# Sliding attention in eleven steps a block, scalings behind the inverse's first blocks, and other paces for gates and finishing

**Profiler page.** One profiled execution on the slowest core, in us unless ns is written; L12 is line 12 of the kernel. 1 busy time (PEld: TensorE's weight loads), 2 busy tenths in 40 slices (PEclk: granted clock), 3 DMA queues, 4 the chain that ended last, 5 costly groups with the idle time before them and its releaser, 6 DMA issues.

```text
span 2769.2 us, 49410 instructions
## 1 busy us (share of the span) xinstructions
PE 2616.1 (94%) x21556; PEld 2283.3 (82%) x21556; DVE 1410.2 (51%) x2153; ACT 1024.6 (37%) x1530; POOL 319.8 (12%) x312
## 2 busy tenths in 40 slices
PE   7998877999997899999989999999998999999998
PEld 5678876777766677889989999997766888999997
DVE  5756646544454556356563346356555445533443
ACT  4333345332344245244332235245333333422333
POOL 2210002200000011023110001024201002100001
PEclk9999999999998999999999999999999999999999
DMA  5222121222331324322223334322254333333332
GB/s 163 70 85 81 38 54 47 61 64 70 99 99 47 94 73 135 93 82 74 73 63 91 92 93 137 93 77 77 77 153 129 99 92 110 99 90 93 94 92 74
DMA packets 424688, 244.11 MB, mean 88 GB/s; under 512 B 11542, under 2 KB 416397, under 8 KB 423952
## 3 DMA queue, kind: packets, MB, share of 16 engines
q1 hardware_dynamic: 424472, 240.95, 30.0%
HBM read 220.85 MB, written 21.10 MB: 87 GB/s over the span
## 4 chain that ended last, share of the span: by engine, by line
PE 82%; DVE 7%; ACT 5%; issue 2%; DMA 2%; POOL 1%; SPq 0%; POOLq 0%; ACTq 0%; DVEq 0%
PE ps L596 71%; PE ps L1273 1%; DVE w_lo L520 1%; ACT w_hi L514 1%; ACT window_b_scores L1837 1%; PE ps L2489 1%; PE ps L1811 1%; PE ps L1803 1%; PE ps L2505 1%; PE ps L2504 1%; PE ps L2508 1%; ACT window_a_scores L1837 0%; PE ps L1366 0%; DMA ds_states<-state_dn 0%; PE ps L1344 0%
## 5 line engine op out<-in xcount | busy, mean ns | idle before, releaser
L514 ACT ACTIVATE w_hi<-w_raw 128x1024 fp32r<-128x1024 f32 x384 | 406.3, 1059 | 1197.4 <-PE ps L596 1174.1
L596 PE MATMUL ps<-act_hi,w_hi 128*128 128x260 f32 (+1 forms) x2688 | 751.0, 334 | 48.8 <-DVE w_lo L520 43.6
L596 PE MATMUL ps<-act_hi,w_lo 128*128 128x260 f32 (+1 forms) x2688 | 724.4, 324 | 0.0
L596 PE MATMUL ps<-act_lo,w_hi 128*128 128x260 f32 (+1 forms) x2688 | 722.6, 323 | 0.0
L520 DVE TENSOR_TENSOR w_lo<-w_raw,w_hi 128x1024 fp32r<-128x1024 f32 x384 | 477.8, 1244 | 162.3 <-ACT w_hi L514 161.9
L596 PEld LDWEIGHTS ps<-act_hi,w_hi 128*128 128x128 f32 x2688 | 450.9, 191 | 113.4 <-DVE w_lo L520 46.8
L596 PEld LDWEIGHTS ps<-act_hi,w_lo 128*128 128x128 f32 x2688 | 451.6, 191 | 41.7
L596 PEld LDWEIGHTS ps<-act_lo,w_hi 128*128 128x128 f32 x2688 | 451.5, 191 | 36.7 <-issue 1.2
L825 DVE TENSOR_TENSOR x<-x,ps 128x512 f32<-128x512 f32 (+1 forms) x160 | 110.4, 690 | 355.9 <-PE ps L596 355.7
L596 PE MATMUL ps<-op_hi_a,w_hi 128*128 128x512 f32 x640 | 266.3, 416 | 16.2 <-DVE w_lo L520 12.7
L596 PE MATMUL ps<-op_hi_b,w_hi 128*128 128x260 f32 x1280 | 260.5, 285 | 0.0
(11 more groups left out here) (565 smaller groups left out, 2554.4 us busy)
## 6 DMA issues: line engine op xcount, KB each, us to landing
w_raw<-mlp_w_up SPq DMA_DIRECT2D x128, 512.0 KB, 4.1
w_raw<-mlp_w_down SPq DMA_DIRECT2D x128, 512.0 KB, 3.8
w_raw<-gla_w_in SPq DMA_DIRECT2D x48, 512.0 KB, 3.8
w_raw<-even_w_in SPq DMA_DIRECT2D x44, 512.0 KB, 3.8
w_raw<-even_w_out SPq DMA_DIRECT2D x16, 512.0 KB, 4.1
w_raw<-gla_w_out SPq DMA_DIRECT2D x16, 512.0 KB, 3.8
x_store_b<-x SPq DMA_DIRECT2D x2, 2080.0 KB, 10.2
x<-x_store_b SPq DMA_DIRECT2D x2, 2080.0 KB, 8.4
```

What stands on the lines that cost most here:

```text
L514: c.nc.scalar.activation(c.w_hi[:, slot], c.w_raw[:, slot], ACT.Copy).then_inc(c.hi_done, 1)
L596: last = t.matmul(c.ps[:, bank + i, 0:half.width], w[:, slot, k, :], x[:, k, half.cols(i)], start=(k == 0 and n == 0), stop=(k == KT - 1 a ...
```

**Timings so far.**

- median of three runs: 2769.57 us (2767.54 to 2772.33)
- the profiled execution: 2770.91 us, span 2769.2 us
- TensorE products busy: 2616.1 us, 94% of the span
- VectorE busy: 1410.2 us, 51%
- ScalarE busy: 1024.6 us, 37%
- chain of work that ended last: PE 82%, DVE 7%, ACT 5%, issue 2%, DMA 2%

**Computes.**

```python
def even_mixer(h, start, S0, conv_buf, k_past, v_past, w_in, ...):
    proj = h @ w_in
    qkv, z, a, b, q_sw, k_sw, v_sw = _split(proj, ...)
    conv, new_buf = causal_conv(qkv, conv_buf, conv_w)
    qd, kd, vd = ...                                  # silu, l2norm of q and k
    o_dn, S = gated_delta_chunked(qd, kd, vd, g, beta, S0)
    o_dn = rmsnorm(o_dn, dn_norm) * silu(z)
    o_sw, new_k, new_v = swa_attention(q_sw, k_sw, v_sw, k_past, v_past, sinks, start)
    return concatenate([o_dn, o_sw], -1) @ w_out, ...

def swa_attention(...):                               # window 128, 8 heads of 64, 2 kv heads
    s = einsum(q, k) * SW_HD ** -0.5 - slopes * rel
    s = where(valid, s, -inf)
    m = maximum(max(s, -1), sink)
    p = exp(s - m)
    p = p / (sum(p, -1) + exp(sink - m))
    return einsum(p, v)

def gated_delta_chunked(...):                         # per chunk, per head
    M = (k * beta) @ k.T * decay * tri_strict
    T = inverse(eye + M)
    v_new = T @ (v * beta) - T @ (k * beta * exp(G)) @ S
    o = (q * exp(G)) @ S + attn @ v_new
    S = S * exp(g_last) + (k * exp(g_last - G)).T @ v_new
# each layer: x += mixer(rmsnorm(x)); x += square(relu(rmsnorm(x) @ up)) @ down
# layer 0 has even_mixer, layer 1 gated linear attention (GLA)
```

**Patch.** The sliding window's block goes from four steps to eleven on all engines: VectorE masks four heads, then four heads, then takes the maximum, then (three steps later) the sums and the scaling in two halves of four heads; ScalarE's exponentials, TensorE's transposes and ScalarE's copies of them come in two halves as well. A block had 19 slabs in half a and 26 in half b, and has 17 and 32. In `Delta`, VectorE scales values and keys (`kdc`, `vb`) behind the first blocks of the inverse (`part0`, `t0`, `n0`) and not ahead of them. The sliding attention of the samples has ten steps in 50 slabs, not six in 34. The gates have seven steps in 14 slabs for half a (eight in 16 before) and nine in 50 for half b (ten in 20 before). The finishing phases other than the first have 44 slabs, not 21. The early norm's sum is taken one tile earlier.

```diff
@@ make_plan
-    plan[c.turnover + 1].sums = c.early
+    plan[c.turnover].sums = c.early
@@ DeltaGates
-        self.paces = [2] * 4 + [2] * half.pieces + [2] + [2] * half.pieces + [2]
+        self.paces = [2] * 7 if half is FIRST else [8, 6, 6, 4, 8, 4, 6, 4, 4]
...
+        if half is SECOND:
+            pool.wait_ge(*self.V.at("low"))
@@ Delta.tensor
-            pe.wait_ge(V.sem, V.at(b, "vb"))
@@ Delta.vector
             last.then_inc(*did("blocks"))
-            dve.wait_ge(T.sem, T.at(b, "kn"))
-            dve.wait_ge(S.sem, S.at(b, "rest"))
-            v.tensor_tensor(self.kdc[:], C, per_head(self.rest[:]), ALU.mult).then_inc(*did("kdc"))
-            dve.wait_ge(T.sem, T.at(b, "vn"))
-            v.tensor_tensor(self.vb[:], E, per_head(self.ecols[:, HEADS:2 * HEADS]), ALU.mult).then_inc(*did("vb"))
             yield
...
                         ).then_inc(*did("n0"))
+            dve.wait_ge(T.sem, T.at(b, "kn"))
+            dve.wait_ge(S.sem, S.at(b, "rest"))
+            v.tensor_tensor(self.kdc[:], C, per_head(self.rest[:]), ALU.mult).then_inc(*did("kdc"))
             yield
             for level in range(1, LEVELS):
...
+                if level == 1:
+                    dve.wait_ge(T.sem, T.at(b, "vn"))
+                    v.tensor_tensor(self.vb[:], E, per_head(self.ecols[:, HEADS:2 * HEADS]), ALU.mult).then_inc(*did("vb"))
                 yield
@@ Window
-        self.paces = [1, 12, 4, 2] * len(half.blocks)
+        self.paces = [1, 1, 1, 2, 2, 2, 2, 2, 1, 2, 1] * len(half.blocks)
         if half is SECOND:
-            self.paces = [2, 14, 6, 4] * len(half.blocks) + [2, 2]
+            self.paces = [2, 2, 2, 5, 3, 4, 4, 3, 2, 3, 2] * len(half.blocks) + [2, 2]
@@ Window.tensor
-            yield
-            pe.wait_ge(V.sem, V.at(b, "sc"))
+            for _ in range(6):
+                yield
             for h in range(SWH):
+                if h % 4 == 0:
+                    pe.wait_ge(V.sem, V.at(b, f"sc{h // 4}"))
...
+                if h % 4 == 3:
+                    yield
             yield
@@ Window.scalar
-            yield
+            for _ in range(4):
+                yield
             act.wait_ge(V.sem, V.at(b, "es"))
             for h in range(SWH):
...
-            last.then_inc(*did("exp"))
+                if h % 4 == 3:
+                    last.then_inc(*did(f"exp{h // 4}"))
+                if h == 3:
+                    yield
             a(self.es[:], self.es[:], ACT.Exp).then_inc(*did("es"))
             yield
+            yield
+            yield
             for j in range(4):
+                if j == 2:
+                    yield
@@ Window.vector
                     last.then_inc(*did(f"b{bank - 4}"))
+                if h == 3:
+                    yield
+            yield
             dve.wait_ge(at.sem, at.at(b, "b3"))
...
             v.tensor_tensor(self.es[:], c.sinks[:], self.mx[:], ALU.subtract).then_inc(*did("es"))
+            yield
+            yield
+            yield
             dve.wait_ge(S.sem, S.at(b, "es"))
...
-            v.tensor_tensor(self.sc[:, :, lo:], self.sc[:, :, lo:],
-                            self.rd[:].unsqueeze(2).to_broadcast([P, SWH, W2 - lo]), ALU.mult).then_inc(*did("sc"))
+            for n in range(2):
+                hs = slice(SWH // 2 * n, SWH // 2 * (n + 1))
+                v.tensor_tensor(self.sc[:, hs, lo:], self.sc[:, hs, lo:],
+                                self.rd[:, hs].unsqueeze(2).to_broadcast([P, SWH // 2, W2 - lo]), ALU.mult
+                                ).then_inc(*did(f"sc{n}"))
+                yield
             yield
             yield
             yield
@@ WindowSamples (and yields in its tensor, scalar and vector to match)
-        self.paces = [8, 4, 6, 8, 4, 4]
+        self.paces = [8, 4, 6, 4, 4, 4, 6, 4, 4, 4]
@@ Finish
-        self.paces = [3] * 7
+        self.paces = [3] * 7 if turn == 0 else [8, 8, 6, 6, 6, 6, 6]
```

More of the change, by code:

```diff
@@ L1215, in __init__ @@
                          + " x5 diagonal x6 v o")
-        self.V = c.marks("delta_by_vector", "beg diff el rest att decb mt blocks kdc vb part0 t0 n0 "
+        self.V = c.marks("delta_by_vector", "beg diff el rest att decb mt blocks part0 t0 n0 kdc vb "
                          + " ".join(f"inv{n}" for n in range(1, TOP)) + " first0 first1 t5 t6 past left s")
@@ L1731, in __init__ @@
         self.T = c.marks("window_by_tensor", "vt sc0 sc2 sc1 sc3 tr0 tr1 tr2 tr3 o")
-        self.S = c.marks("window_by_scalar", "k0 k1 k2 exp es p0 p1 p2 p3 o")
-        self.V = c.marks("window_by_vector", "vn b0 b2 b1 b3 max mx nm es sums rd sc")
+        self.S = c.marks("window_by_scalar", "k0 k1 k2 exp0 exp1 es p0 p1 p2 p3 o")
+        self.V = c.marks("window_by_vector", "vn b0 b2 b1 b3 max mx nm es sums rd sc0 sc1")
         self.G = c.marks("window_by_gpsimd", "rel late early")
-        self.paces = [1, 12, 4, 2] * len(half.blocks)
+        self.paces = [1, 1, 1, 2, 2, 2, 2, 2, 1, 2, 1] * len(half.blocks)
         if half is SECOND:
-            self.paces = [2, 14, 6, 4] * len(half.blocks) + [2, 2]
+            self.paces = [2, 2, 2, 5, 3, 4, 4, 3, 2, 3, 2] * len(half.blocks) + [2, 2]
     def over(self, eng):
@@ L2036, in scalar @@
         a(self.es[:], self.es[:], ACT.Exp).then_inc(*self.S("es"))
-        yield
+        for _ in range(3):
+            yield
         act.wait_ge(*self.T.at("probs"))
```

**After the run.** Change in run time: -3.0%.

The change takes 2684.15 us (median of four runs, 2682.75 to 2691.63) against 2768.56 us before: a ratio of 0.9696, with a 95% interval of 0.9685 to 0.9707.

What follows compares the result with a forecast made beforehand. TensorE was taken to bound the kernel, busy nearly always except where a mixer phase holds VectorE. The terms summed to 52 us, so 2769.6 - 52 = 2718 us, with a range of 2692 to 2749 us.

Steps and rivals of the forecast that it cites:

- The clock: Across the kernel, a steadier TensorE should lose less clock: an estimated 5 us.
- Half b's window: In half b's sliding attention, 32 slabs for 26 should hide the block's chain: 19 of 24.2 us of TensorE idle.
- samples and half b's finishing: Where the samples' attention and half b's finishing run, the new steps give 5 of 10.3 us of TensorE idle.
- Half a's window: In half a's sliding attention, 17 slabs for 19, TensorE still waits for scaled scores: 9 of 22.4 us gained.
- Gates and the other finishing phases: Gates and finishing phases outside half b's, priced as an estimate from the samples and half b's finishing stretch: 10 us.
- The inverse's first blocks two operations earlier: On VectorE, the inverse's first blocks come two operations earlier: 4 of the 10.3 us of waits.
- The strongest way to slower: In-order TensorE stalls on half a's scaled scores and leftover finishing runs bare: near 2785 us; chance of slower 0.07.

**Why the prediction was wrong.**

The main cause of the 84 us is that TensorE stalls far less behind mixer steps of the other engines, and so runs far less at half clock behind such stalls. In the traces its idle time fell by 60.7 us and the busy time of its products by 24.9 us. Two edits brought most of it: VectorE's window step was cut at its wait for ScalarE's exponentials (33 us, against the old four steps with as many slabs of dense work), and the finishing phases got 46 slabs for 21 (31 us by themselves). TensorE's waits for split weights, most of which stood behind VectorE's long window step, fell from 56.3 to 3.9 us. The direction and this mechanism were foreseen; the sum of 52 us was too small. It had 47 us of idle (60.7 measured) and 5 us of clock (24.9 measured), so of what it lacked the clock makes 20 us and the idle time 14 us.

- *The clock: "an estimated 5 us".* This step failed most. The busy time of as many products fell by 24.9 us, and the mean granted clock rose from 0.975 to 0.988. Laid over its busy time, the clock records show TensorE busy at half clock for 111.4 us before and 58.2 us after; half of the difference is 26.6 us. A stall of 6.9 us in half b's window was followed by 6.4 us at a clock of 0.52. The prediction saw granted clocks of 0.89 to 0.92 and gave no working for its price. The Trainium skill (TensorE: Matmul & The Clock Gate, "HAM oscillation — how this bites in real kernels") prices throttled time at half of itself as lost; by that page the two mean clocks give an estimate of 0.025 x 2769 - 0.012 x 2684 = 37 us. The measured 24.9 us is less; in the stall shown, part of the slow time fell on idle, where it costs nothing.
- *Half b's window: 19 of 24.2 us of idle; samples and half b's finishing: 5 of 10.3 us.* The stretch that holds them all went from 288.5 to 242.5 us, with 30.3 us less idle and 15.7 us less busy. The idle terms were 6 us too small; the clock made the rest.
- *Half a's window: 9 of 22.4 us.* The stretch of its window and finishing is 18.6 us shorter, 13.7 us of it idle. With the old gates the new window gave nothing there (176.4 us against 173.2 us); with the new gates the cut is worth 8.4 us. TensorE does wait there for the scaled scores, as foreseen: 13.6 us in four waits, for 2.8 us in one before.
- *Gates and the other finishing phases: 10 us, priced from the samples' stretch.* This failed as well. The finishing phases' new slabs alone, on the kernel before, took 31 us off: 6.8 us in half b's stretch and 24.4 us in the two GLA halves, from which the prediction took no row. In the changed kernel the two GLA stretches are 21.7 us shorter, 16.5 us of it idle. Putting the gates' old slabs back costs 7 us, with intervals that just touch.
- *The inverse's first blocks two operations earlier: 4 of 10.3 us of waits.* This failed: the waits hardly moved (10.0 us). With the order put back they were 2 us longer and the time 5 us, within the spread of the runs; not settled. Half a's gates and delta took 8.8 us longer than before, not less, 1.1 us of it idle: with the gates' old slabs the stretch was 171.8 us, not 183.6 us.
- *Cut or slabs.* The forecast gave the window's gain to both together. With the old four steps at the new count of slabs the kernel took 2717.6 us, 33 us more than with the cut; with eleven steps at the old 26 slabs in half b it took 2688.7 us, 5 us more, within the spread. The cut is what brings the window's gain.
- *The strongest way to slower* (TensorE stalls in order on the scaled scores, and finishing runs bare at the gate) came true only in its first half, at 13.6 us in half a; the finishing phases, with more slabs, gained.

Alone, the window is worth 39 us and the finishing phases 31 us. The gates (7 us) and the scalings (5 us, unsettled) were only taken out of the changed kernel. These add up to 82 of 84 us, but that is in part luck, as the parts are not independent: the new window gained nothing in half a with the gates' old slabs. The samples' ten steps (48 slabs by their paces, not 50) and the earlier sum of the norm were not tried by themselves.

**What to carry to other kernels.**

Where phases are woven into in-order queues, a step should hold no wait for another engine's long work between operations that dense work stands behind: cut the step at that wait. Price a TensorE stall by its idle time plus what the slow work behind it loses, both read from the granted clock around it. And read each phase that the change touches in its own rows: the two GLA halves' finishing alone took 24 us off, where gates and finishing together had been given 10 us from a neighbour's rows.

**What the runs showed of the hardware that was not expected.**

After a 6.9 us gap TensorE's granted clock stayed near half for 6.4 us in which it was busy throughout. Shorter gaps did the same. In half a's delta phase after the change a wait of 1.4 us for VectorE's part of the inverse was followed, after 1.6 us of work, by 6.8 us at half clock; in half a's window a gap of 3.3 us was followed by 9.9 us at full clock:

```profile
160.00:168.80 8.80, 8.77 (x163) 1.00 0.22 61
168.80:170.20 1.40, 0.03 (x1) 1.00 0.00 0
170.20:171.80 1.60, 1.60 (x12) 0.98 0.70 168
171.80:178.60 6.80, 6.80 (x26) 0.50 0.13 38
...
374.80:378.10 3.30, 0.02 (x1) 1.00 0.60 159
378.10:388.00 9.90, 9.88 (x102) 1.00 0.20 53
```

So the length of a gap alone did not settle whether the clock fell, and no run here shows what did. Such shifts cost as much as some of the intended parts gained: with two slabs fewer in half a's gates the stretch of half a's gates and delta had a clock of 0.94 and 23.6 us of idle, with the old slabs 0.97 and 18.4 us, and it was 11.8 us longer.
